# Linear attention between the projection's products, a product ring of two banks, and the output weights split in the last stage

## The chip, the cores and the metric

One core of a Trainium2 chip runs the whole program. Times are device microseconds. The kernel before was timed in three runs: median 3981.41 us, from 3966.19 to 3986.78.

## The reference, cut to what matters

Two transformer blocks on 2048 tokens of width 1024, in fp32. The change touches the second. Its input projection makes queries, keys, values and gate of a band attention (q, k, v, ag), and queries and keys, values, gate and a 16-wide low-rank factor of a gated linear attention (gqk, gv, gg, glr):

```
gate_logit = glr @ w_gla_gate + b_gla_gate
log_a = log_sigmoid(gate_logit) / 16
o = gla_chunked(gq, gk, gv, log_a)       # 4 heads, chunks of 64 tokens; exp(-|L_t - L_s|) within
                                         # a chunk, a carried state from the chunks before
gla = rmsnorm(o) * gla_norm_g * silu(gg)
mix = concat(band_attention * silu(ag), gla) @ w_out
r = alpha * h + mix
r = r + sigmoid(r @ w_ple_gate + b) * (p @ w_ple)
h = layer_norm(r)
```

## The kernel before, in words

The program is a row of stages, each with one hand-written program per engine (SyncE, GpSimd, ScalarE, VectorE, TensorE) and a barrier behind it (`stage`, line 92). Every engine, and every engine's DMA queue, works in its written order and waits on counted signals. Large products have three passes of fp32r matmuls (`products`, line 119: low x high, high x low, high x high), so each operand is split into a high part by ScalarE and a low part by VectorE (`low_part`, line 142).

`project` (line 1453) makes the projection. Half the tokens at a time, it goes through eight blocks of columns (`BLOCKS`, line 1448): 16 runs, numbered from 0, 116 products in all, one of 24 matmuls of 128x128 by 128x512 each. One generator, `order` (line 1481), gives all engines the same list: weights of the next run (four pieces, loaded through a staging ring of two by SyncE, split by ScalarE and VectorE) at the start of a run, or before its third product where the block is the first one; tiles of tokens to be turned; two steps that finish the layer norm of half the tokens (`Leaving`, line 1074: squares and a scaling on ScalarE, statistics on VectorE, a multiplication on GpSimd) at the starts of runs 1 and 2; and the products. A product lands in one of six banks (`cnt % 6`); ScalarE evicts it into one of four buffers in SBUF (`p_ring`, line 1577), and GpSimd issues its store to DRAM (line 1545).

`band_attention` (line 1643) is the next stage; the change leaves its work as it is.

`gated_linear_attention` (line 1932) is a stage of its own: eight units of 512 tokens for a pair of heads, each of four pair steps (two chunks of 64 tokens, two heads). A unit's decay comes from a logit, a log-sigmoid, a scan (VectorE), and exponentials (ScalarE). A pair step has four parts on TensorE: the weights within the chunks (eight 64x64 matmuls) and a transpose of the decayed keys (`kdT`, evicted by ScalarE); the outer products for the state (line 2276); the outputs within (line 2293) and across chunks (line 2301). VectorE carries the state. The parts of successive steps stand one behind the other in TensorE's list. Beside that, ScalarE and VectorE split the ten pieces of `w_out` and `w_ple` here, for the output block.

`output_block` (line 2308) goes through 16 tiles of 128 tokens: product with `w_out`, residual, turn, product with `w_ple` and gate product with `w_ple_gate`, layer norm, store. SyncE loads the first two tiles, then the eight pieces of `w_ple_gate` through two places of the residual ring, then the row vectors, then the third tile. TensorE turns the third mix tile ahead of the first gate product.

## Time and profile before

| | us |
|---|---|
| profiled execution | 3981.85 |
| its span, first to last instruction | 3980.1 |
| mean granted TensorE clock over the span | 0.925 |
| TensorE matmul busy | 3569.4 (90%) |
| VectorE busy | 1755.8 (44%) |
| ScalarE busy | 1067.7 (27%) |
| GpSimd busy | 498.4 (13%) |

Busy time is the sum of instruction records; matmuls are pipelined and their ends are modelled, so records overlap. The granted clock is a share of 2.4 GHz, and it has two levels, 1.2 and 2.4 GHz: 0.50 is the lower one throughout. A timeline row gives start, length, engine, source line and operands, and in brackets how long the engine had been idle and what released it. L120 to L122 are the three passes of `products`, L134 the transposes, L143 the low parts.

### The profile page before, as it was taken

To read this page: it belongs to the slowest core of one execution; us is meant where nothing else is said; L and a number is where in the kernel's file an instruction comes from. 1 tells how busy PE (TensorE), PEld (TensorE's weight loads), DVE (VectorE), ACT (ScalarE), POOL (GpSimd) and SP (SyncE) were. 2 spreads that over 40 slices of the span, in tenths; PEclk is the share of its full clock that TensorE was granted. 3 is DMA by queue.
4 is the path that set the end of the run, shared out by engine and by line. 5 is a ranking of instruction groups with operands and counts; after the bars stand their busy time and mean duration, and the time that the engine had idled before them with its cause. 6 is when DMAs were issued, how large, how long until landed. Compare 5 with 4: busy or idle time off the path is not lost. (4 is left out here: it accounts for less than half of the span.)

```text
span 3980.1 us, 42772 instructions
## 1 busy us (share of the span) xinstructions
PE 3569.4 (90%) x17428; PEld 2892.1 (73%) x17428; DVE 1755.8 (44%) x2581; ACT 1067.7 (27%) x1818; POOL 498.4 (13%) x578
## 2 busy tenths in 40 slices
PE   7955779899999998999999799999969976679997
PEld 6843458688888876888888688788859864367776
DVE  2266544444444457444444432110127755533333
ACT  3211342211111113111111132221126654322222
POOL 0046300000000001000000012000115620001111
PEclk9966989899999999999999999999979985589998
DMA  3100022511111123111111223332234322332110
GB/s 124 38 6 13 6 90 96 177 56 48 48 48 48 48 81 125 48 48 48 48 48 38 77 99 141 107 116 90 78 112 117 96 68 80 101 123 69 52 69 22
DMA packets 217956, 293.20 MB, mean 74 GB/s; under 512 B 29056, under 2 KB 158872, under 8 KB 215680
## 3 DMA queue, kind: packets, MB, share of 16 engines
q1 hardware_dynamic: 205264, 249.36, 20.6%
q0 software_dynamic: 10192, 32.71, 2.1%
q10 hardware_dynamic: 2304, 8.39, 0.5%
q8 instruction: 139, 2.28, 0.2%
q14 instruction: 57, 0.47, 0.0%
HBM read 226.13 MB, written 66.25 MB: 73 GB/s over the span
## 5 line engine op out<-in xcount | busy, mean ns | idle before, releaser
L120 PE MATMUL bank<-n_hi,gate_up_lo 128*128 128x512 f32 x1408 | 548.0, 389 | 0.2 <-DVE n_lo L143 0.2
L121 PE MATMUL bank<-n_lo,gate_up_hi 128*128 128x512 f32 x1408 | 548.0, 389 | 0.0
L122 PE MATMUL bank<-n_hi,gate_up_hi 128*128 128x512 f32 x1408 | 548.0, 389 | 0.0
L1344 DVE TENSOR_TENSOR ff_acc<-ff_acc,bank 128x1024 f32<-128x1024 f32 x352 | 418.2, 1217 | 28.8 <-PE bank L122 5.2
L1332 DVE TENSOR_TENSOR ff<-silu,bank 128x512 f32<-128x512 f32 x88 | 60.5, 687 | 624.2 <-PE bank L122 610.9
L120 PEld LDWEIGHTS bank<-n_hi,gate_up_lo 128*128 128x128 f32 x1408 | 264.3, 188 | 55.2 <-issue 0.4
L121 PEld LDWEIGHTS bank<-n_lo,gate_up_hi 128*128 128x128 f32 x1408 | 264.3, 188 | 54.9
L122 PEld LDWEIGHTS bank<-n_hi,gate_up_hi 128*128 128x128 f32 x1408 | 264.4, 188 | 54.8
L120 PE MATMUL bank<-down_hi,ff_lo 128*128 128x512 f32 x704 | 277.2, 394 | 17.0 <-DVE ff_acc L1344 8.5
L121 PE MATMUL bank<-down_lo,ff_hi 128*128 128x512 f32 x704 | 276.0, 392 | 0.0
L122 PE MATMUL bank<-down_hi,ff_hi 128*128 128x512 f32 x704 | 275.8, 392 | 0.0
L143 DVE TENSOR_TENSOR pw_lo<-pw_stage,pw_hi 128x1024 fp32r<-128x1024 f32 (+1 forms) x64 | 68.9, 1095 | 441.6 <-ACT pw_hi L1557 441.4
L120 PE MATMUL bank<-pw_hi,hT_lo 128*128 128x512 f32 x512 | 202.4, 395 | 0.3 <-DVE pw_lo L143 0.3
L121 PE MATMUL bank<-pw_lo,hT_hi 128*128 128x512 f32 x512 | 200.6, 392 | 0.0
L122 PE MATMUL bank<-pw_hi,hT_hi 128*128 128x512 f32 x512 | 200.5, 392 | 0.0
L1282 ACT ACTIVATE ff_hi<-ff 128x512 fp32r<-128x512 f32 x88 | 55.6, 632 | 483.7 <-DVE ff L1332 483.7
L1577 ACT ACTIVATE p_ring<-bank 128x512 f32<-128x512 f32 (+1 forms) x116 | 68.3, 595 | 412.1 <-PE bank L122 394.7
L1146 POOL TENSOR_TENSOR ff_acc<-ff_acc,row_lin_g 128x1024 f32<-128x1024 f32 x16 | 41.3, 2617 | 1059.1 <-ACT ff_acc L1112 1059.1
L120 PEld LDWEIGHTS bank<-down_hi,ff_lo 128*128 128x128 f32 x704 | 133.4, 189 | 45.9 <-DVE ff_acc L1344 9.2
L120 PE MATMUL bank<-hT_hi,pw_lo 128*128 128x512 f32 x416 | 161.9, 389 | 0.0
L121 PE MATMUL bank<-hT_lo,pw_hi 128*128 128x512 f32 x416 | 161.9, 389 | 0.0
L122 PE MATMUL bank<-hT_hi,pw_hi 128*128 128x512 f32 x416 | 161.9, 389 | 0.0
(355 smaller groups left out, 7205.9 us busy)
## 6 DMA issues: line engine op xcount, KB each, us to landing
pw_stage<-in_w_in SPq DMA_DIRECT2D x56, 512.0 KB, 4.3
ff_stage<-in_w_gate SPq DMA_DIRECT2D x44, 512.0 KB, 4.0
ff_stage<-in_w_up SPq DMA_DIRECT2D x44, 512.0 KB, 5.3
ff_stage<-in_w_down SPq DMA_DIRECT2D x44, 512.0 KB, 3.5
x_ring<-in_x SPq DMA_DIRECT2D x16, 512.0 KB, 3.4
x_res<-in_x SPq DMA_DIRECT2D x16, 512.0 KB, 3.4
h<-x_res ACTq DMA_DIRECT2D x16, 512.0 KB, 2.6
z<-h SPq DMA_DIRECT2D x16, 512.0 KB, 4.0
```

What stands on the lines that cost most here:

```text
L120: e.matmul(out, lhs[1], rhs[0], start=first, stop=False)
L121: e.matmul(out, lhs[0], rhs[1], start=False, stop=False)
L122: return e.matmul(out, lhs[0], rhs[0], start=False, stop=last)
L143: return e.tensor_tensor(lo, src, hi.bitcast(F32), ALU.subtract)
L1146: e.tensor_tensor(acc[:, i, :], acc[:, i, :], self.lg[:, :], ALU.mult).then_inc(*self.h_g.up())
L1282: e.activation(f_hi[:, J % 2, nh * W5:(nh + 1) * W5], ff[:, nh, :], ACT.Copy).then_inc(*f_high.up())
L1332: e.tensor_tensor(ff[:, nh, :], sil[:, nh, :], bank(2 * nh + 1), ALU.mult).then_inc(*mult.up())
L1344: e.tensor_tensor(both, both, banks[pair][:, :, :], ALU.add).then_inc(*added.up())
L1577: e.activation(o_sb[0:rows, cnt % 4, :], bank(cnt % 6)[0:rows, :], ACT.Silu if name in ("ag", "gg") else ACT.Copy, scale=scale).then_inc(* ...
```

## The change

The stage of the linear attention is gone. Its parts become entries of `order` in the projection, at product numbers that `gla_order` gives: for the first half of the tokens one pair step every 3.2 products from product 30 on, for the second one every 1.64 from 86.5 on, each step in two places (`within` of the step before and `weigh`; `across` of the step before and `carry`). The blocks of columns stand in another order, so that the operands of the linear attention come first. Its loads wait for the stores of the projection's results (`out_st`), and its buffers lie in memory that the layer norm has left. It takes five banks, one of them shared with the turned tiles, so products and logits share a ring of two; the buffers of evicted results are two as well. Units go through the first half of the tokens for both head pairs, then through the second. In the output block all 18 pieces of weights are loaded and split in the stage: eight of `w_out` ahead of the first tile, six (two of `w_ple`, four of `w_ple_gate`) after the first, four after the second; the first product, the embedding product and the first gate wait piece by piece.

The diff, cut to its core:

```diff
             p = project(c, leave)
         band_attention(c, p)
-        out_w = [c.sb(ctx, f"ow_{n}", [P, KT, D], F32R, "right") for n in ("hi", "lo")]
-        ple_w = [c.sb(ctx, f"oq_{n}", [P, 2, D], F32R, "right") for n in ("hi", "lo")]
-        gated_linear_attention(c, p, out_w, ple_w)
-        output_block(c, out_w, ple_w)
+        output_block(c)
 
 
...
-BLOCKS = (("v", 1024, W5, "tok"), ("k", 512, W5, "T"), ("q", 0, W5, "T"), ("ag", 1536, W5, "tok"),
-          ("gqk", 2048, W5, "T"), ("gv", 2560, W5, "tok"), ("glr", 3584, 16, "T"),
-          ("gg", 3072, W5, "tok"))
+BLOCKS = (("gv", 2560, W5, "tok"), ("gqk", 2048, W5, "T"), ("gg", 3072, W5, "tok"),
+          ("glr", 3584, 16, "T"), ("k", 512, W5, "T"), ("v", 1024, W5, "tok"), ("q", 0, W5, "T"),
+          ("ag", 1536, W5, "tok"))
+GLA_C = 64
+GLA_UT = 4
+GLA_UNITS = tuple((hp, 2 * half + n) for half in range(2) for hp in range(2) for n in range(2))
+GLA_M = GLA_UT * len(GLA_UNITS)
+
...
+def gla_order():
+    for half, t0, dt in ((0, 30.0, 1.6), (1, 86.5, 0.82)):
+        def turn(j):
+            return t0 + 2 * dt * j
+
+        for j in range(4 * GLA_UT + 2):
+            m = 16 * half + j
+            u, m_ = divmod(m, GLA_UT)
+            if j == 0:
+                put(t0 - 4, "fetch", u)
+                put(t0 - 3, "logit", u)
+                put(t0 - 2, "prepare", u)
+            if 1 <= j <= 16:
+                put(turn(j), "within", m - 1)
+            if j < 16:
+                put(turn(j), "weigh", m)
+                if m_ == 1 and j < 12:
+                    put(turn(j), "fetch", u + 1)
+                    put(turn(j) + dt, "logit", u + 1)
+                if m_ == 2:
+                    put(turn(j), "gate_in", u)
+                    if j < 12:
+                        put(turn(j), "prepare", u + 1)
+                if m_ == 3:
+                    put(turn(j), "gate", u)
+            if j >= 4 and m_ == 1:
+                put(turn(j), "finish", u - 1)
+            if 1 <= j <= 16:
+                put(turn(j) + dt, "across", m - 1)
+            if j < 16:
+                put(turn(j) + dt, "carry", m)
+    return at
...
-        o_sb = c.sb(st, "p_ring", [P, 4, W5])
+        o_sb = c.sb(st, "p_ring", [P, 2, W5])
...
+                    for step in steps.pop(behind[n] + m, ()):
+                        yield step
...
+        for event in order():
+            if event[0] in ("product", "logit"):
+                ring[event] = len(ring)
+        ends = [ring["product", n, n_products(n) - 1] + 1 for n in range(len(runs))]
...
+                elif what == "fetch":
+                    u, = at
+                    hp, n = GLA_UNITS[u]
+                    i, last = u % 2, behind[nb * (u // 4) + 4] - 1
+                    ts_, vs = slice(n * W5, (n + 1) * W5), slice(hp * 2 * P, (hp + 1) * 2 * P)
+                    for x in range(2):
+                        e.wait_ge(*out_st[x]((last - x) // 2 + 1))
+                    if u == 0:
+                        for x in range(HT):
+                            e.wait_ge(*leave.h2_st[x](1))
+                        e.dma_start(gn, row_source(c, "gla_g", 4 * P)).then_inc(*gain_in.up())
+                    else:
+                        e.wait_ge(*mults(5 * u))
+                        e.wait_ge(*product(ring["logit", u - 1] + 1))
+                    if u >= 2:
...
-                    e.wait_ge(*product(cnt + 1))
-                    if cnt >= 4:
-                        e.wait_ge(*out_st[cnt % 4](cnt // 4))
-                    e.activation(o_sb[0:rows, cnt % 4, :], bank(cnt % 6)[0:rows, :],
+                    e.wait_ge(*product(at_ + 1))
+                    if cnt >= 2:
+                        e.wait_ge(*out_st[cnt % 2](cnt // 2))
...
+                elif what == "logit":
+                    u, = at
+                    hp, i, at_ = GLA_UNITS[u][0], u % 2, ring["logit", u]
+                    e.wait_ge(*product(at_ + 1))
+                    if u == 0:
+                        e.wait_ge(*lr_in(1))
+                    if u >= 2:
+                        e.wait_ge(*o_mm(UT * (u - 1)))
+                        e.wait_ge(*kd_turned(UT * (u - 1)))
+                    e.activation(tmp[:, i, :], bank(at_ % 2), ACT.Identity,
+                                 bias=c.col("bgate", hp)).then_inc(*out.up())
+                    e.wait_ge(*out(at_ + 1))
+                    e.activation(eL[:, i, :], tmp[:, i, :], ACT.Abs).then_inc(*ls_step.up())
+                    e.wait_ge(*ls_step(3 * u + 1))
+                    e.activation(eL[:, i, :], eL[:, i, :], ACT.Exp, scale=-1.0).then_inc(
+                        *ls_step.up())
+                    e.wait_ge(*ls_step(3 * u + 2))
+                    e.activation(eL[:, i, :], eL[:, i, :], ACT.Ln, bias=1.0).then_inc(
+                        *ls_step.up())
...
-                    if cnt >= 6:
-                        e.wait_ge(*out(cnt - 5))
+                    if at_ >= 2:
+                        e.wait_ge(*out(at_ - 1))
...
+                elif what == "logit":
+                    u, = at
+                    hp, at_ = GLA_UNITS[u][0], ring["logit", u]
+                    e.wait_ge(*lr_in(u + 1))
+                    e.wait_ge(*gw_in(1))
+                    e.wait_ge(*out(at_ - 1))
+                    e.matmul(bank(at_ % 2), gw[:, hp * P:(hp + 1) * P], lr_[:, :], start=True,
...
+                elif what == "across":
+                    across(at[0], 0)
+                    across(at[0], 1)
+                elif what == "carry":
+                    carry(at[0], 0)
+                    carry(at[0], 1)
...
-def output_block(c, out_w, ple_w):
+def output_block(c):
...
+        pieces = ([("w_out_2", k, o_hi, o_lo) for k in range(KT)]
+                  + [("w_ple_2", k, q_hi, q_lo) for k in range(KP)]
+                  + [("w_ple_gate_2", k, g_hi, g_lo) for k in range(KT)])
+        NWP = len(pieces)
...
             fetch(0)
-            fetch(1)
-            for k in range(KT):
-                if k >= 2:
-                    e.wait_ge(*w_low(k - 1))
-                e.dma_start(r[:, 2 + k % 2, :], t["w_ple_gate_2"][0, k * P:(k + 1) * P, :]
-                            ).then_inc(*w_in[k % 2].up())
+            for j, (name, k, _, _) in enumerate(pieces):
+                if j >= 2:
+                    e.wait_ge(*w_low(j - 1))
+                e.dma_start(r[:, 2 + j % 2, :], t[name][0, k * P:(k + 1) * P, :]).then_inc(
+                    *w_in[j % 2].up())
+                if j == 1:
...
+                if n == 1:
+                    for j in range(KT + KP + 4, NWP):
+                        split(j)
...
+                if n == 0:
+                    for j in range(KT, KT + KP + 4):
+                        split(j)
...
-                        contraction(e, bank(h), [(x_hi[:, k, :], x_lo[:, k, :]) for k in range(KT)],
-                                    [(out_w[0][:, k, cs], out_w[1][:, k, cs])
-                                     for k in range(KT)]).then_inc(*wo_mm.up())
+                        for k in range(KT):
+                            if n == 0 and h == 0:
+                                e.wait_ge(*w_low(k + 1))
+                            done = products(e, bank(h), (x_hi[:, k, :], x_lo[:, k, :]),
+                                            (o_hi[:, k, cs], o_lo[:, k, cs]), k == 0, k == KT - 1)
+                        done.then_inc(*wo_mm.up())
...
+                    if m == 0:
+                        e.wait_ge(*w_low(KT + KP))
...
+                            if m == 0 and h == 0:
+                                e.wait_ge(*w_low(KT + KP + k + 1))
```

## Rows read from the trace of the kernel before

**Rows 1.** Stages: length, busy us of PE, PEld, DVE, ACT, POOL; clock, DMA, GB/s.
```profile
2247.00:2933.00 686.00, 653.38 (x2912) 541.02 (x2912) 125.46 (x145) 162.95 (x240) 84.17 (x124) 0.98 0.31 105
2933.00:3255.00 322.00, 273.41 (x2128) 256.15 (x2128) 220.60 (x496) 198.54 (x429) 150.50 (x168) 0.93 0.39 101
3255.00:3484.00 229.00, 150.57 (x1320) 84.15 (x1320) 122.59 (x320) 94.82 (x300) 21.41 (x21) 0.50 0.32 99
3484.00:3980.00 496.00, 443.46 (x2016) 362.16 (x2016) 173.24 (x312) 130.46 (x184) 76.49 (x32) 0.95 0.19 67
```

**Rows 2.** Timeline of SyncE's DMA queue, linear attention and output block: start, us, instruction.
```profile
3255.42 0.34 SPq L2009 DMA_DIRECT2D glr_sb<-p_glr  x1
...
3255.81 0.42 SPq L2010 DMA_DIRECT2D w_gg<-in_w_gla_gate  x1
...
3483.81 0.33 SPq L2345 DMA_DIRECT2D mix_ring<-mix  x1
...
3512.20 0.44 SPq L2345 DMA_DIRECT2D mix_ring<-mix  x1
```

**Rows 3.** Timeline of TensorE in the linear attention: start, us, instruction, count.
```profile
3258.89 14.02 PE L2236 MATMUL bank<-glr_sb,w_gg 16*128 16x512 f32 x16 [10.57 <-DMA w_gg<-in_w_gla_gate]
...
3331.00 0.70 PE L2276 MATMUL bank<-gv_sb,kdT 64*64 64x128 f32 x8
...
3335.21 0.71 PE L2276 MATMUL bank<-gv_sb,kdT 64*64 64x128 f32 x8
```

**Rows 4.** Waits in the linear attention: us in total, times, longest.
```profile
PEld bank L2301 <- PE bank L2293: 29.7, 64, 0.5
...
PEld bank L2276 <- issue: 9.2, 31, 1.2
```

**Rows 5.** Timeline of ScalarE in the projection; in brackets idle time before, and releaser.
```profile
2324.27 0.60 ACT L1577 ACTIVATE p_ring<-bank 128x512 f32<-128x512 f32 x1 [4.84 <-PE bank L122]
...
2324.76 2.00 ACT L1557 ACTIVATE pw_hi<-pw_stage 128x1024 fp32r<-128x1024 f32 x2
...
2338.16 1.28 ACT L1109 ACT_TABLE_LOAD   x1
...
2350.97 2.02 ACT L1577 ACTIVATE p_ring<-bank 128x512 f32<-128x512 f32 x4
...
2359.88 0.60 ACT L1577 ACTIVATE p_ring<-bank 128x512 f32<-128x512 f32 x1 [6.89 <-DMA p_k<-p_ring]
...
2378.03 1.04 ACT L1105 ACTIVATE h_junk<-ff_acc 128x1024 f32<-128x1024 f32 x1
...
2395.54 2.02 ACT L1577 ACTIVATE p_ring<-bank 128x512 f32<-128x512 f32 x4
...
2498.84 0.34 ACT L1557 ACTIVATE pw_hi<-pw_stage 128x32 fp32r<-128x32 f32 x2
...
2502.83 0.23 ACT L1557 ACTIVATE pw_hi<-pw_stage 128x32 fp32r<-128x32 f32 x1 [1.48 <-DMA pw_stage<-in_w_in]
```

**Rows 6.** Timeline of GpSimd in the projection's second and third runs.
```profile
2357.17 2.17 POOL L1545 DMA_DIRECT2D p_k<-p_ring  x4
...
2392.32 12.19 POOL L1146 TENSOR_TENSOR ff_acc<-ff_acc,row_lin_g 128x1024 f32<-128x1024 f32 x4 [23.11 <-ACT ff_acc L1112]
```

**Rows 7.** Timeline of TensorE in the projection's first run.
```profile
2291.12 1.97 PE L134 MATMUL bank<-ident,h_ring 128*128 128x128 f32 x8 [5.43 <-DMA h_ring<-h]
...
2295.45 0.44 PE L120 MATMUL bank<-pw_hi,hT_lo 128*128 128x512 f32 x1
...
2299.63 1.03 PE L134 MATMUL bank<-ident,h_ring 128*128 128x128 f32 x8
```

**Rows 8.** Timeline of ScalarE in the output block.
```profile
3493.87 1.06 ACT L2394 ACTIVATE og_hi<-r_ring 128x1024 fp32r<-128x1024 f32 x1 [3.77 <-DMA r_ring<-in_w_ple_gate]
...
3514.01 1.06 ACT L2394 ACTIVATE og_hi<-r_ring 128x1024 fp32r<-128x1024 f32 x1 [1.49 <-DMA r_ring<-in_w_ple_gate]
```

**Rows 9.** Timeline of VectorE in the output block.
```profile
3549.50 0.69 DVE L2456 TENSOR_TENSOR ple_g<-bank,row_b_ple 128x512 f32<-128x512 f32 x1 [2.63 <-PE bank L122]
```

More of the change, by code:

```diff
@@ L1543, in gpsimd @@
                         dst = p[name][cc * P:cc * P + rows, t0:t0 + W5]
-                    e.wait_ge(*out(cnt + 1))
-                    e.dma_start(dst, o_sb[0:rows, cnt % 4, :]).then_inc(*out_st[cnt % 4].up())
+                    e.wait_ge(*out(ring["product", n, m] + 1))
+                    e.dma_start(dst, o_sb[0:rows, cnt % 2, :]).then_inc(*out_st[cnt % 2].up())
+                elif what == "gate":
+                    u, = at
+                    hp = GLA_UNITS[u][0]
+                    g_ = gn[:, hp * 2 * P:(hp + 1) * 2 * P]
+                    g_ = bass.AP(tensor=g_.tensor, offset=g_.offset,
+                                 ap=[list(g_.ap[0]), [0, UT], [1, 2 * P]])
+                    if u == 0:
+                        e.wait_ge(*gain_in(1))
+                    e.wait_ge(*gg_in(u + 1))
+                    e.tensor_tensor(gate, gate, g_, ALU.mult).then_inc(*gated.up())
         def scalar(e):
@@ L1555, in scalar @@
                         if n >= 2 and piece == 0:
-                            e.wait_ge(*product(behind[n - 1]))
+                            e.wait_ge(*product(ends[n - 2]))
                         e.activation(w_hi[:, n % 2, ks, 0:w], wst[:, x, :, 0:w],
@@ L1570, in scalar @@
                     cnt = behind[n] + m
+                    at_ = ring["product", n, m]
                     name, _, w, kind = BLOCKS[runs[n][1]]
@@ new lines, in tensor, with across, carry @@
+        def tensor(e):
+            def across(m, hh):
+                i, m_, r = m // UT % 2, m % UT, slice(C * hh, C * (hh + 1))
+                e.wait_ge(*within_mm(m + 1))
+                e.wait_ge(*state_made(made[chunk(m, 1)]))
+                for x in range(2):
+                    hp, n = chunk(m, x)
+                    done = e.matmul(bank(5 + hh)[C * x:C * (x + 1), 0:P],
+                                    qf[r, i, m_ * P + C * x:m_ * P + C * (x + 1)],
+                                    state[r, hp, n % NS, :], start=False, stop=True)
+                if hh:
+                    done.then_inc(*o_mm.up())
+            def carry(m, x):
+                nonlocal steps
+                if m >= GLA_M or chunk(m, x)[1] + 1 == NCK:
+                    return
+                steps = m + 1
+                i, r = m // UT % 2, slice(C * x, C * (x + 1))
+                hp, n = chunk(m, x)
+                e.wait_ge(*kdT_out(m + 1))
+                e.wait_ge(*v_in[i](m // UT // 2 + 1))
+                if m:
+                    e.wait_ge(*state_made(carried(m - 1)))
+                if x:
+                    e.wait_ge(*kv_mm(kv_no[hp, n] - 1))
+                else:
+                    e.wait_ge(*h_low(2 * tiles))
+                for hh in range(2):
+                    done = e.matmul(bank(4)[C * hh:C * (hh + 1), x * P:(x + 1) * P],
+                                    kdT[r, C * hh:C * (hh + 1)],
+                                    v[r, i, m % UT, hh * P:(hh + 1) * P], start=True, stop=True)
+                done.then_inc(*kv_mm.up())
+            tiles = steps = 0
@@ L1611, in tensor @@
                             e.wait_ge(*h_low(2 * (r - 1) + g + 1))
-                        turns(e, bank(6 + g), [hr[:, r % 2, k * P:(k + 1) * P]
-                                               for k in range(4 * g, 4 * g + 4)],
+                        if g and steps:
+                            e.wait_ge(*state_made(carried(steps - 1)))
+                        turns(e, bank((7, 4)[g]), [hr[:, r % 2, k_ * P:(k_ + 1) * P]
+                                               for k_ in range(4 * g, 4 * g + 4)],
                               ident).then_inc(*h_turned.up())
@@ L1616, in tensor @@
                     n, m = at
-                    cnt, i = behind[n] + m, n % 2
+                    i, at_ = n % 2, ring["product", n, m]
                     half, b = runs[n]
@@ L2425, in vector, with split @@
                 half_low(x_hi, x_lo, 4 + g_, m_high, 0, g_, m_low)
-            for k in range(KT):
-                e.wait_ge(*w_high(k + 1))
-                low_part(e, g_lo[:, k, :], r[:, 2 + k % 2, :], g_hi[:, k, :]).then_inc(*w_low.up())
+            def split(j):
+                _, k, hi, lo = pieces[j]
+                e.wait_ge(*w_high(j + 1))
+                low_part(e, lo[:, k, :], r[:, 2 + j % 2, :], hi[:, k, :]).then_inc(*w_low.up())
+            for j in range(KT):
+                split(j)
             for n in range(NT + 1):
@@ L2444, in vector @@
                         "p (j c) -> p j c", j=KP), p_hi[:, :, :]).then_inc(*p_low.up())
+                if n == 1:
+                    for j in range(KT + KP + 4, NWP):
+                        split(j)
                 if n + 1 < NT:
@@ L2447, in vector @@
                         half_low(x_hi, x_lo, 4 + g_, m_high, n + 1, g_, m_low)
+                if n == 0:
+                    for j in range(KT, KT + KP + 4):
+                        split(j)
                 if n >= 1:
```

655 lines of the change are left out of this document (272 added, 383 removed).

## Prediction

> **What bounds the kernel now.** First the busy table by stage: from 2247 to 3980 us there are four stages with a barrier between them, the projection, the band attention, the gated linear attention and the output block. TensorE is busy for 653 of 686 us in the first and 443 of 496 us in the last, at granted clocks of 0.98 and 0.95; in the linear attention for 151 of 229 us, at 0.50 [rows 1]. Next the DMA queue of SyncE, which gives the length of that stage: its first load is issued at 3255.42, the first of the output block at 3483.81, so 228.4 us [rows 2]. Then TensorE's timeline inside it: a pair of chunks comes round in 4.21 us where nothing is late (3331.00 to 3335.21), all of it at 1.2 GHz [rows 3]. The waits say what else is in it: two stops a pair for its own results, 29.7 us over 64 [rows 4]. So the stage is bound by a serial chain on a half-empty TensorE, and the projection by TensorE itself: its products follow at 5.44 us, as an eviction of 0.60 with 4.84 of waiting for TensorE before it shows (2324.27) [rows 5].
>
> **The change, part by part.** *The stage goes:* -228.4 us, if every pair step finds a place between products. The step list has its last entry at product 114 of 116, so no tail is left; the store of the last 512 rows lies beside the last product.
>
> *The pair steps.* 32 steps of 20 small matmuls and one transpose now stand on the path, in two places each. The trace has them at 1.2 GHz only. Half of 4.21 is 2.1 us, and I add an estimated 0.2 us for each of two hand-overs, as a record of a product's matmul (0.44 at 2295.45 [rows 7]) lasts 0.2 longer than its place in the queue, 5.44 / 24 = 0.23: 2.5 x 32 = 80 us. Lower end: both own waits (0.46 each) fall away because a product lies between, (4.21 - 0.93) / 2 = 1.64, 52 us. Upper end: the period as it stands, 135 us. I take 80, since the stretches with dense products ran at the upper clock [rows 1].
>
> *The eight logits* (a ring place each): sixteen records in 14.02 us at 1.2 GHz [rows 3], so 0.9 us each at 2.4 GHz and 0.2 for the hand-over: 9 us. From nothing (hidden in a stall) to 14.
>
> *The ring of two banks.* Before, ScalarE could be six products late. Now product n waits for the eviction of product n-2, so ScalarE may be away for 10.9 us from the start of a run of products. It goes through one list in order. At run 1 it splits the next weights and then normalises four tiles before its first eviction: 2324.76 to 2350.97, 26.2 us [rows 5]. With 0.6 before and after, TensorE waits 26.2 + 1.2 - 10.9 = 16.5 us where it now goes on. At run 2 the next weights are the narrow ones: 4.2 us (2498.84 to 2503.06), then the same normalisation, 17.5 us (2378.03 to 2395.54) [rows 5]; 4.2 + 17.5 + 1.2 - 10.9 = 12 us. There the result buffers in SBUF, two for four, add a little: GpSimd's four multiplications from 2392.32 let the stores go only 12.2 us later, 9 us after the first evictions, and a store frees its buffer 2.7 us after its issue (2357.17 to 2359.88) [rows 5, 6], so 2 us more. Together 30 us; lower end 25, upper 40 if the stores hold the second pair of products too.
>
> *Cold restarts.* After 5.4 us of idleness TensorE's eight transposes took 1.97 us, not 1.03, and the first six matmuls until 2295.45; 4.33 us from 2291.12, against 2.2 at the upper level, so 2.1 us lost [rows 7]. Two stalls: 4 us.
>
> *Ordinary run starts.* Splitting takes 26.2 - 17.5 = 8.7 us; 8.7 + 1.2 = 9.9 against 10.9: hidden with 1 us to spare, by two products. That cover is gone where a logit takes a ring place right behind the run's first product (logits 1 and 3): product 5.4, pair step 1.2, logit 0.9 = 7.5 against 9.9, so 2.4 us each. At product 84 ScalarE has the chain of logit 4 (four passes of some 0.6, as an eviction, and a table load of 1.28 [rows 5]) before the 8.7 us of weights: 3.7 + 8.7 + 1.2 = 13.6, 3 us over. Sum 8; between 3 and 30, as each of 14 starts may lose up to 2.
>
> *Logit 4.* Its loads wait on SyncE's queue for the store of the last low-rank product, which ends just before. Eviction 0.6, store 2.7, three issues of 0.45, landing 3.1 (3255.81 to 3258.89, an upper bound [rows 2, 3]): 7.8 us of idle TensorE, and a restart, 10 us. Behind the waiting load on that queue stand the next run's weights, wanted a whole run later. Logit 0 has a product more to hide the same loads. From 4 to 14.
>
> *Waits of the tiles in run 7* for the state in their shared bank: eight times about 0.6 us, two 128-column updates of VectorE: 5 us; 0 to 8. ScalarE's and VectorE's other new work lies under products: an estimated 3 us a pair step on each, against 8.9 us (1.64 products) or more between steps. On GpSimd one multiplication of the gates a unit, 3 us like each of the four above, delays a store whose buffer is wanted 10.9 us later; on SyncE a unit's six issues stand between weights that are wanted a run later. Both nothing; if that cover fails it is the 2 us per run start above.
>
> *The output block.* It splits 18 pieces of weights, not 8, and nothing of it is hidden in another stage. Splitting runs at (3514.01 - 3493.87) / 7 = 2.88 us a piece, bound by a staging ring of two [rows 8]. Today the second half of the first gate is read by VectorE at 3549.50, 65.7 us after the stage's first load [rows 2, 9]. After: first split at +6.5 (an estimate: today +10.1, behind six loads; then behind three), the eight pieces of the output weights done at +29; the second half of the first product, partly at 1.2 GHz, until +37; second tile ready +40.5, its product until +52. The third mix tile is queued on SyncE behind all 18 pieces and three rows (today behind 8: 3512.20 [rows 2]): pieces 9 to 18 go through from +40 to +65, the tile lands at +67, and TensorE turns it before the first gate: turn 2, embedding product 5 at the lower clock, gate 11 (two products): +85.5. So +20 us; from 10 (the loads run ahead) to 29 (ten pieces end to end).
>
> **Sum**, against the profiled execution's 3981.85 us (span 3980.1), which lies 0.4 us above the median of the runs: -228.4 + 80 + 9 + 30 + 4 + 8 + 10 + 5 + 20 = -62, so 3920 us. I count differences under 0.5%, 20 us, as no change.
>
> **Rivals.**
> 1. *The small matmuls cost as much as at 1.2 GHz.* For it: nothing in the trace shows them faster, and between the transpose and the 64-row matmuls the weight load stood 9.2 us in 31 steps for no visible reason, 0.3 us each [rows 4]. Five such changes of form a step, 0.3 x 5 x 32 = 48 us in place of the 13 of hand-overs, give 3955; the full period, 3975. Against it: eight transposes between products take 1.03 us in all [rows 7]. The Trainium skill, "TensorEngine Tiling (Array Packing)", section Key Properties, says that a change of tiling mode drains the engine, and every step changes it; this is the rule behind this rival. The 0.3 us agree with it, though another cause isn't excluded.
> 2. *Slower: the clock falls and stays.* If the short stops between products and pair steps leave TensorE at 1.2 GHz in the second half's stretch (products 84 to 116, a step every 1.6 products), each product costs 24 x 0.2 = 4.8 us more: all 32 give 154 us and 4074 us. It decides from some 17 products on (82 us). For it: the same steps ran at 0.50 for 229 us with TensorE two thirds busy [rows 1], and it was low after a stop of 5.4 us [rows 7]. Against it: band attention, with small work and short stops, held 0.93 over its stage, its start included [rows 1]. The Trainium skill, "TensorE: Matmul & The Clock Gate", section "A second HAM failure mode: psum-queue depth-cycling", describes such swings from small stops at bank changes; only the 0.50 of this stage speaks for it here.
> 3. *Cheaper than counted.* Steps at 52 us, small stalls (8, 10 and 5) hidden by each other at 5 together, output 14: 228.4 - 52 - 9 - 30 - 4 - 5 - 14 = -114, 3868 us. For it: stalls give late engines time to catch up, and I added them singly.
> 4. *The steps don't fit between the products* but queue behind a late SyncE or ScalarE, and a part of the second half's 16 steps follows the last product at the old 4.2 us or more: 16 x 4.2 = 67 us, less the 40 that they would have cost inside: about 3950.
>
> **How the numbers follow.** Forecast 0.58, and 3895 to 3945 by itself; rival 1 0.14 (3945 to 3985); rival 2 0.07; rival 3 0.17 (3850 to 3895); rival 4 0.04. The range 3868 to 3972 leaves out rival 2, the top of rival 1 and half of rival 3. Faster by over 0.5% (under 3961): forecast, rivals 3 and 4, and under half of rival 1: 0.84. Within: 0.09. Slower: 0.07.
>
> **What would show it.** The projection's stage 130 to 160 us longer, with two TensorE waits of 12 to 17 us for ScalarE's evictions at its second and third runs, one of about 8 us for the low-rank load before logit 4, and a clock near 0.95. Small matmuls at about half of today's spacing. The first gate's result some 85 us after the output block's first load. Wrong if the stage at 0.50 only moves, as a clock under 0.8 in the projection, or if the two long waits are missing.

## The result, and the profile after

The changed kernel takes 3954.58 us (median of 12 runs, 3950.15 to 3971.93), the kernel before 3981.49 (12 runs); their ratio is 0.9948, 95% interval 0.993 to 0.9965. The sign and the range of the forecast hold, its size doesn't: 27 us less, not 62. The profiled execution took 3953.8 us, its span is 3952.1, 28.0 under the span before, with TensorE busy for 3511.4 us (89%), VectorE 1764.6 (45%), ScalarE 1100.9 (28%), GpSimd 497.9 (13%) and a mean granted clock of 0.943.

| us, from each stage's first load on SyncE to the next one's (the projection from its first piece of weights) | before | after | difference | forecast |
|---|---|---|---|---|
| stages ahead of the projection (unchanged code) | 2247.5 | 2232.9 | -14.5 | 0 |
| projection | 691.7 | 886.7 | +195.0 | +146 |
| band attention | 316.3 | 317.7 | +1.4 | 0 |
| linear attention | 228.4 | none | -228.4 | -228 |
| output block | 496.3 | 514.8 | +18.5 | +20 |

The first line is chance: the fourteen profiles of this study (both kernels and twelve experiments), which all have the same code there, reach the projection at 2232 to 2252 us. So stages are compared below, not only times; of the 28 us between the two profiles the change itself makes 13.5. The runs agree with that: they fall into two groups some 15 us apart (before, two of twelve near 3967 and ten from 3977 to 3987; after, eight from 3950 to 3956 and four from 3968 to 3972), and group by group the change is worth 14 and 11 us.

The busy table of the changed kernel by stage (projection, band attention, output block, and a stretch of 80 us inside the projection) answers to [rows 1]:

```profile
2233.00:3119.00 886.00, 762.06 (x4232) 600.40 (x4232) 240.34 (x488) 281.01 (x570) 104.31 (x137) 0.93 0.30 101
3119.00:3437.00 318.00, 274.26 (x2128) 256.92 (x2128) 220.90 (x496) 198.54 (x429) 150.49 (x168) 0.93 0.40 102
3437.00:3952.00 515.00, 441.87 (x2016) 362.36 (x2016) 185.54 (x322) 140.99 (x194) 76.33 (x32) 0.93 0.22 75
2540.00:2620.00 80.00, 79.36 (x479) 62.30 (x477) 18.11 (x46) 27.25 (x59) 8.93 (x13) 1.00 0.28 94
```

The stage at 0.50 is gone, and the last row, full of products and pair steps, stands at 1.00. What the steps cost there is read from TensorE's timeline: between these two rows lie three products and one pair step, and nothing waits but the step itself, 0.16 us for its own result.

```profile
2765.21 0.47 PE L1997 MATMUL bank<-ff_acc 64*64 64x64 f32 x16
...
2784.13 0.47 PE L1997 MATMUL bank<-ff_acc 64*64 64x64 f32 x16
```

18.92 - 3 x 5.44 = 2.60 us a step; a stretch of three products, a step and a logit (2593.45 to 2613.39, 19.94) is longer by 1.02. TensorE's long waits in the projection are the next rows, taken from the same timeline (in brackets the idle time before, and what ended it):

```profile
2336.85 0.79 PE L120 MATMUL bank<-hT_hi,pw_lo 128*128 128x512 f32 x1 [16.81 <-ACT p_ring L1741]
2396.87 0.80 PE L120 MATMUL bank<-pw_hi,hT_lo 128*128 128x512 f32 x1 [13.83 <-ACT p_ring L1741]
2466.50 2.07 PE L1981 MATMUL bank<-glr_sb,w_gg 16*128 16x512 f32 x2 [13.03 <-DMA glr_sb<-p_glr]
2516.91 0.79 PE L120 MATMUL bank<-pw_hi,hT_lo 128*128 128x512 f32 x1 [3.30 <-ACT p_ring L1741]
2629.78 1.11 PE L134 MATMUL bank<-ident,h_ring 128*128 128x128 f32 x4 [9.02 <-DMA h_ring<-h]
2712.33 0.77 PE L120 MATMUL bank<-pw_hi,hT_lo 128*128 128x512 f32 x1 [7.37 <-ACT p_ring L1741]
2865.48 2.07 PE L1981 MATMUL bank<-glr_sb,w_gg 16*128 16x512 f32 x2 [7.28 <-DMA glr_sb<-p_glr]
2884.23 0.50 PE L120 MATMUL bank<-hT_hi,pw_lo 128*128 128x512 f32 x1 [3.96 <-ACT p_ring L1741]
3018.38 1.12 PE L2011 MATMUL bank<-ff_acc,row_lin_b 64*64 64x128 f32 x8 [7.55 <-DVE row_lin_g L1864]
```

Three of these stand in the forecast with their cause and near their size: the two behind the normalisations and logit 4's (2865.48). The three at run starts stand in it too small: 3.30 at logit 1 and 7.37 at logit 3 at 2.4 each, 3.96 at the run that starts with product 84, at 3. The tile's 9.02 does not stand in it: the forecast had the tiles of run 7 wait for VectorE's state in their shared bank, and those waits are 1.26, 0.49 and 0.56 us; this one ends with the tile's load, for which the kernel before waited 5.85. Logit 0's 13.03 and the waits for VectorE's copies of a pair step's result (7.55, with 1.89 and 0.60) are what it missed. TensorE's idle time inside the projection grew by about 82 us (114.9 against 28.5, less the 4.8 that belong to the pair steps); the steps and logits take 83 + 8; the other 22 of the 195 are what is lost after the waits, when the first matmuls come at half speed. After the wait of 7.37 us:

```profile
2712.90 0.63 PE L121 MATMUL bank<-pw_lo,hT_hi 128*128 128x512 f32 x1
2713.32 0.63 PE L122 MATMUL bank<-pw_hi,hT_hi 128*128 128x512 f32 x1
...
2717.51 0.40 PE L120 MATMUL bank<-pw_hi,hT_lo 128*128 128x512 f32 x1
2717.74 0.39 PE L121 MATMUL bank<-pw_lo,hT_hi 128*128 128x512 f32 x1
```

Twelve matmuls follow each other at 0.43 us and then at 0.23: 12 x 0.2 = 2.4 us.

In the output block the third mixed tile is waited for as forecast, at TensorE, and VectorE reads the two halves of the first gate 85.3 and 90.7 us after the stage's first load at 3437.31 ([rows 9] for before: 65.7):

```profile
3510.78 1.97 PE L134 MATMUL bank<-ident,mix_ring 128*128 128x128 f32 x8 [19.80 <-DMA mix_ring<-mix]
```
```profile
3522.61 0.69 DVE L2492 TENSOR_TENSOR ple_g<-bank,row_b_ple 128x512 f32<-128x512 f32 x1 [8.51 <-PE bank L122]
...
3528.05 0.69 DVE L2492 TENSOR_TENSOR ple_g<-bank,row_b_ple 128x512 f32<-128x512 f32 x1 [2.64 <-PE bank L122]
```

### The profile page after: what moved, and what is told of

The parts are those of the page before. It is cut to its first block and busy times, and to the rows that moved or that the text cites. A ratio compares the mean times of both kernels' runs of the same rounds, so it can differ in the third digit from the quotient of the medians.

```text
span 3952.1 us, 42988 instructions
## 1 busy us (share of the span) xinstructions
PE 3511.4 (89%) x17428; PEld 2859.8 (72%) x17428; DVE 1764.6 (45%) x2615; ACT 1100.9 (28%) x1858; POOL 497.9 (13%) x570
```

## Experiments

Unless said otherwise, an experiment edits the changed kernel; the ratio is to runs of the kernel before taken beside it (medians from 3981.5 to 3986.8 us). "Projection" and "output" are the stage lengths of its one profile. The same code for the projection took 886.7 and 881.5 us (the changed kernel, and "third tile's load earlier"), so a difference of less than some 5 us between two profiles says nothing.

| | time, us | ratio, 95% interval | projection | output |
|---|---|---|---|---|
| before | 3981.5 | 1 | 691.7 | 496.3 |
| changed kernel | 3954.6 | 0.9948 (0.993 to 0.9965) | 886.7 | 514.8 |
| step lists later | 3954.9 | 0.9926 (0.9909 to 0.9942) | 874.6 | 515.6 |
| logit last in its slot | 3960.6 | 0.9937 (0.9921 to 0.9954) | 883.5 | 513.2 |
| six banks until logit 0 | 3933.6 | 0.9875 (0.9859 to 0.9891) | 852.4 | 515.3 |
| no linear attention | 3821.0 | 0.9579 (0.9556 to 0.9602) | 742.8 | 513.4 |
| before, with a ring of two | 4024.1 | 1.0096 (1.0081 to 1.0111) | 731.9 | 495.3 |
| VectorE's logit part later | 3957.2 | 0.9929 (0.9913 to 0.9946) | 873.8 | 513.7 |
| four edits | 3888.5 | 0.9755 (0.9739 to 0.9772) | 824.9 | 500.7 |
| third tile's load earlier | 3954.4 | 0.9917 (0.9901 to 0.9933) | 881.5 | 503.9 |
| no linear attention, narrow run sixth | 3826.5 (one run) | | 761.0 | 513.7 |
| the same, copies moved | 3798.7 (one run) | | 733.4 | 513.0 |
| weights spread | 3910.0 | 0.9818 (0.9792 to 0.9844) | 829.7 | 515.0 |
| four edits and weights spread | 3851.2 | 0.9674 (0.9651 to 0.9697) | 784.1 | 500.3 |

**Step lists later.**

```diff
-    for half, t0, dt in ((0, 30.0, 1.6), (1, 86.5, 0.82)):
+    for half, t0, dt in ((0, 32.0, 1.6), (1, 88.5, 0.78)):
```

> Both halves of the step list start two products later (32 and 88.5, the second at a step of 0.78 products), so that logits 0 and 4 have two products more for their loads and logits 1, 2 and 3 fall behind products that are not the first of a run. Theory A (the forecast failed on what stands in front of late items in the in-order queues: SyncE's for logit 0 and 4, ScalarE's at logits 1 and 3): of the waits of TensorE in the changed kernel's projection 13.0 shrinks to 2, 7.3 and 7.4 and 3.3 go, with four restarts of about 2 us: 29 + 8 = 37 us less, about 3917 us; the pair steps keep their 2.3 us each. Theory B (the pair steps and their changes of form cost more than counted, stalls only take turns): the waits move to the next late item, 3945 to 3955 us.

The projection lost 12.1 us, a third of what theory A said. The waits of logits 1, 3 and 4 went. But in place of logit 0's 13.03 a product at the same point waited for an eviction, and the waits for VectorE's copies grew from 10.0 to 20.7 us, the tile's from 9.0 to 12.2. So logit 0's loads are not the cause of their wait; something at that point is late anyway.

```profile
2468.01 0.80 PE L120 MATMUL bank<-hT_hi,pw_lo 128*128 128x512 f32 x1 [11.43 <-ACT p_ring L1741]
...
2959.04 1.11 PE L2011 MATMUL bank<-ff_acc,row_lin_b 64*64 64x128 f32 x8 [7.55 <-DVE row_lin_g L1864]
```

**Logit last in its slot.** The entry of the next unit's logit is put into the step list behind those of the pair step's second part.

> In its slot the logit of the next unit comes behind the pair step's second part instead of ahead of it, so VectorE copies the step's result before it goes into the logit's chain. Theory A: the waits of TensorE for VectorE's chain (7.5 and 1.9 us at logits 6 and 7) go with two restarts of about 2 us: 13 us less, about 3942 us. Theory B: TensorE waits for the next of the chain instead, 3950 to 3955 us.

3.2 us, not 13, and less than two profiles of the same code differ by: the waits for the copies fell to 4.8 us, and the next step's first matmuls waited 2.0 for VectorE instead. Nearer to B.

**Six banks until logit 0.**

```diff
+        def ring_bank(at_):
+            return bank((0, 1, 2, 3, 5, 6)[at_ % 6] if at_ < wide else at_ % 2)
...
-                    if at_ >= 2:
+                    if at_ >= wide:
                         e.wait_ge(*out(at_ - 1))
+                    elif at_ >= 6:
+                        e.wait_ge(*out(at_ - 5))
```

> Until logit 0 the products go through six banks (four of those that the pair steps use later are empty until then), from there on through two; the two result buffers in SBUF stay. If the ring alone makes the two waits behind the normalisations (16.8 and 13.8 us), they go with two restarts of 2 us: 35 us less, but logit 0, whose loads hang on SyncE's queue and the normalisation's stores and not on TensorE, then comes earlier against them and gives back up to as much: 3920 if it gives back nothing, 3945 if its wait grows from 13 to 38. Rival (the two result buffers in SBUF hold the evictions as well, their stores being late behind GpSimd's multiplications): the waits only move by a few products, 3950 to 3955.

34.3 us off the projection: both waits behind the normalisations are gone, and the forecast's 34 for them was right. The two result buffers hold TensorE up nowhere there. Logit 0 still waits 11.0, neither 13 + 25 nor 0, so its wait is tied to ScalarE, VectorE and SyncE at the fifth run, not to a time.

**No linear attention.** The step list is empty.

> The linear attention is left out of the projection: no loads, logits, pair steps or stores of it, and its half of the mixed rows is filled by two copies inside DRAM of another block of the same size. What stays of the change is the ring of two and the output block. Theory A: 32 pair steps at 2.34 and eight logits at 1.05 are 83 us, their waits (13.0, 9.0, 7.5, 7.4, 7.3, 4.0, 3.3, 1.9) 53, some seven restarts 14: 150 us less, about 3805 us. As the forecast counted it (80 + 9 + 5 + 8 + 10): 112 less, 3843. Theory B (pair steps dearer than counted, at 3.5 us or more): over 190 us less, under 3765.

143.9 us off the projection, close to the 150 of theory A and 32 over the forecast's own count; theory B is out. And the third wait is there without any logit. SyncE's queue, ScalarE and TensorE in this kernel:

```profile
2464.25 3.73 SPq L1156 DMA_DIRECT2D h<-ff_acc  x4
2468.02 1.85 SPq L1619 DMA_DIRECT2D pw_stage<-in_w_in  x2
```
```profile
2474.76 1.06 ACT L1726 ACTIVATE pw_hi<-pw_stage 128x1024 fp32r<-128x1024 f32 x1 [11.14 <-DMA pw_stage<-in_w_in]
```
```profile
2484.67 0.79 PE L120 MATMUL bank<-hT_hi,pw_lo 128*128 128x512 f32 x1 [10.35 <-ACT p_ring L1747]
```

The stores of the four normalised tiles wait for VectorE's last additions and hold the loads of the fifth run's weights behind them; ScalarE is 11.14 us idle for those with the fifth run's first evictions queued behind, while the narrow run covers only two products. In the changed kernel the same happens at 2443.36 (stores), 2447.13 (loads) and 2453.75 (ScalarE, 10.99 idle), and the loads of logit 0 come still behind, at 2459.46.

**Before, with a ring of two.** In the kernel before, banks and result buffers of the products become two, nothing else.

> The kernel before with nothing changed but the product ring: two banks and two result buffers in SBUF. Its projection took 691.7 us. The kernel without the linear attention in the projection took 742.8, with three waits for evictions (16.8, 14.8, 10.4). Theory A: the ring makes the first two wherever the normalisation stands (31 us and two restarts of 2, +35, stage 727, time about 4016 us), and the third comes from the new order of the blocks, in which the narrow run with its two products follows right behind the normalisation, so it is missing here. Rival: the third is the ring's too, behind whatever run is third: +51, stage 743, about 4030 us.

731.9: +40.2, with waits of 16.92 and 17.46 us and no third. Theory A, 5 over its number, since here the weights behind the second normalisation are wide.

**VectorE's logit part later.** VectorE's part becomes an event of its own, a slot later:

```diff
                 if m_ == 2:
                     put(turn(j), "gate_in", u)
                     if j < 12:
-                        put(turn(j), "prepare", u + 1)
+                        put(turn(j), "decay", u + 1)
...
+                if m_ == 2 and j < 12:
+                    put(turn(j) + dt, "prepare", u + 1)
```

> VectorE's part of a logit (log-sigmoid, running sum, differences) comes in the slot after ScalarE's part, and the preparation half a slot behind that, so that VectorE no longer stands behind ScalarE's chain with the pair step's copies queued behind it. Theory A (in-order VectorE behind ScalarE's table loads and passes): the waits of 7.5, 1.9 and 0.6 us for VectorE's copies go with two restarts: projection 886.7 to about 873. Rival (the dense second half is short of VectorE or ScalarE in sum, so a wait only moves, as it did when the logit was put last in its slot, 883.5): 880 to 887.

873.8: theory A's number, partly by luck. The waits of 7.5 and 1.9 are gone, and 0.6 us of waiting for copies is left. But a new wait of 5.98 us (unit 4's preparation) gave more than half of that back, and waits that the edit was not meant for got shorter, the tile's from 9.0 to 5.8 and the one at the run start at product 84 from 4.0 to 1.3.

**Four edits.**

> Four changes at once: six banks until logit 0; step lists from products 34 (step 1.65) and 88 (0.81), so that the six banks reach over the start of the fifth run and no logit stands at a run's start; VectorE's part of a logit one slot later; the first two tiles of the second half loaded ahead of that run's weights; and in the output block the third tile of the mixed rows loaded behind ten pieces of weights in place of eighteen. If the waits are each by itself (theory A): of the projection's 886.7 go 34 (the six banks, measured), 13 and a restart (start of the fifth run), 11 (run starts), 7 and a restart (logit 4), 10 (VectorE) and 9 (tile) with four more restarts: about 790; output block 514.8 to about 500; time about 3840 us. Theory B (waits take each other's place): projection 840 to 855, about 3905 us.

824.9 and 3888.5 us, between the two. What was left: 2.3 and 2.8 us for evictions, 4.9 at a tile, and 6.9, 5.0, 6.5 and 1.3 for VectorE's copies. At one of those VectorE stands in the middle of a set of weights with the copy behind it: a gap of 3.63 us for ScalarE, which waits for a piece's load, then the copy that TensorE waits 6.90 us for.

```profile
2872.14 1.23 DVE L143 TENSOR_TENSOR pw_lo<-pw_stage,pw_hi 128x1024 fp32r<-128x1024 f32 x1 [3.63 <-ACT pw_hi L1733]
2874.37 1.23 DVE L143 TENSOR_TENSOR pw_lo<-pw_stage,pw_hi 128x1024 fp32r<-128x1024 f32 x1 [1.00 <-ACT pw_hi L1733]
2875.51 0.48 DVE L1877 COPY row_lin_g<-bank 128x128 f32<-128x128 f32 x2
```
```profile
2876.14 1.12 PE L2026 MATMUL bank<-ff_acc,row_lin_b 64*64 64x128 f32 x8 [6.90 <-DVE row_lin_g L1877]
```

**Third tile's load earlier.**

```diff
                 if j == 1:
                     fetch(1)
+                if j == KT + KP:
+                    fetch_mix(2)
```

> Only the output block is changed: the third tile of the mixed rows is loaded behind ten pieces of weights, not eighteen. In the changed kernel TensorE waits 19.8 us for it (3510.78), 73 us after the stage's first load, while the last piece is through at about +65. If that wait is the whole of what the split of eighteen pieces costs (18.5 us more than before), the stage falls from 514.8 to about 500, as the gate then waits for its pieces until +65 in place of +76; 12 to 19 us less, about 3940 us. Rival (the ten pieces, split between the first products, are the cost): TensorE waits for pieces in place of the tile, under 5 us less.

The output block fell by 10.9 us to 503.9: the larger part of the 18.5, a little under theory A's 12 to 19. A wait of 5.3 us for VectorE, ahead of the embedding's first product, is new. The 7.6 us that are left are the price of splitting ten more pieces in the stage, less what quicker tiles give back (last section); no run tells the two apart.

**No linear attention, narrow run sixth,** in two forms. In the first the two copies that stand for the missing rows were in the way, as the second expectation says, so it decides nothing.

```diff
-          ("glr", 3584, 16, "T"), ("k", 512, W5, "T"), ("v", 1024, W5, "tok"), ("q", 0, W5, "T"),
+          ("k", 512, W5, "T"), ("v", 1024, W5, "tok"), ("glr", 3584, 16, "T"), ("q", 0, W5, "T"),
```

> The kernel without linear attention in the projection (its half of the mixed rows again filled by two copies of another block), with one more edit: the narrow block comes sixth and not fourth. That kernel took 742.8 us for the projection, with waits for evictions of 16.8, 14.8 and 10.4 us, the last at the start of the fifth run; the kernel before with the ring of two alone took 731.9, with 16.9 and 17.5. Theory A (the third wait comes from the narrow run standing right behind the two normalisations): the waits are 16.9 and 17.5 and no third, 729 to 733 us. Rival (it comes from the ring of two wherever a narrow run of two products stands): a wait of 8 to 13 us at the start of the seventh run, 740 to 745 us.

> As the last kernel without linear attention and with the narrow block sixth, but the two copies that fill the mixed rows are issued two runs earlier and wait only for their own block: in the last kernel they stood on SyncE's queue between the two sets of weights around the narrow run and waited for that run's own stores, which by itself makes the waits of 13.3 and 12.4 us. Theory A (the third wait, 10.4 us in the fourth-place order, comes from SyncE's queue: the stores of the four normalised tiles wait there for VectorE's last addition, and the weights behind them are wanted after two products): with the narrow run away from those stores no wait over 2 us is left behind it; two waits of 17 and 18, 729 to 734 us. Rival (two sets of weights in two products are enough for a wait): 8 us or more after each narrow run, 740 us or more.

The first: 761.0, waits of 16.8, 18.5, 13.3 and 12.4. The second: 733.4, waits of 16.9 and 18.4, and behind the two narrow runs 1.18 and 0.67. Theory A: two sets of weights in two products are no stop by themselves; with the stores ahead of them on SyncE's queue they are. The order of the blocks costs 742.8 - 733.4 = 9.4 us, by one profile of each.

```profile
2546.60 0.50 PE L120 MATMUL bank<-hT_hi,pw_lo 128*128 128x512 f32 x1 [1.18 <-ACT p_ring L1747]
```

**Weights spread,** in the changed kernel and on top of the four edits. Loads and splits become events of one piece:

```diff
+                    if spread and n + 1 < len(runs):
+                        piece = m - 2 if b == 0 else m
+                        if 1 <= piece <= 4:
+                            yield "weights", n + 1, piece - 1
+                        if 0 <= piece <= 3:
+                            yield "load", n + 1, piece
```

> The changed kernel with one edit: the four pieces of the next run's weights are loaded and split one behind each of the run's first products (in the first run of a half from its third), not all at once ahead of the run. Only behind the narrow run, which has two products, they stay together. Theory A (ScalarE and VectorE are away for a whole set of weights, 8.7 us and more where a piece's load is late, and that is what the run starts, the second half's first tiles and part of VectorE's late copies wait for): the waits of 3.3, 7.4, 0.8 and 4.0 us at run starts go, those behind the normalisations shrink from 16.8 and 13.8 to about 8 and 9.6, those for VectorE halve; with some six restarts of 2.2: projection 886.7 to about 840. Rival (the waits come from the logits' and SyncE's order alone): 875 to 887.

829.7, 57.0 us off the projection by this edit alone, 10 more than theory A said. No run start waits any more, and the waits behind the normalisations are 7.7 and 9.1. Left, by TensorE's waits (total, times, longest):

```profile
PE bank L120 <- ACT p_ring L1749: 16.8, 2, 9.1
PE bank L2019 <- DVE row_lin_g L1872: 13.8, 4, 7.5
PE bank L1989 <- DMA glr_sb<-p_glr: 13.3, 2, 7.9
```

TensorE's waits in the projection fell by 46 us in all. They are shorter by 15.5 us at run starts, 13.8 behind the normalisations, 8.2 at the tiles of run 7, 7.7 at logit 0, and 5.5 at a tile at the stage's start, for which the kernel before waits as well (5.43 [rows 7]); in the changed kernel its row is

```profile
2276.02 1.97 PE L134 MATMUL bank<-ident,h_ring 128*128 128x128 f32 x8 [5.52 <-DMA h_ring<-h]
```

In one thing theory A was wrong: the waits for VectorE's copies did not halve but grew, from 10.0 to 13.8 us.

> The kernel of four edits (3888 us, projection 824.9) with the weights spread as well. It still waits 2.3 and 2.8 us for evictions, 4.9 for VectorE at a tile, and 6.9, 5.0, 6.5 and 1.3 for VectorE's copies, 30 us, with some six restarts. Theory A: two thirds go, projection about 800, time about 3863 us. Rival (the late copies wait for the store of the unit before, since its rows have one buffer, and for the Sqrt in ScalarE's order): 815 to 825, 3880 to 3890 us.

784.1 and 3851.2 us, 16 under theory A; the fastest of the kernels that do all the work, 3.3% under the kernel before. Its busy table, projection and output block:

```profile
2247.00:3031.00 784.00, 740.69 (x4232) 587.71 (x4232) 245.95 (x488) 283.89 (x574) 106.33 (x137) 0.98 0.34 114
3350.00:3850.00 500.00, 442.09 (x2016) 362.37 (x2016) 185.37 (x322) 140.78 (x194) 76.33 (x32) 0.94 0.23 77
```

The projection is 92.4 us longer than before, and 32 pair steps at 2.6 and eight logits at 1.02 are 91, so on balance nothing else is left of its cost, and the clock is back at 0.98. It is a balance: 9 us of new waits remain (the longest 4.92, for a copy of VectorE's), and as much is gone of what the kernel before waits for itself, 5.43 for a tile at the stage's start and 3.35 of 5.85 for one in run 7.

## Why the prediction was right in sign and wrong in size

| term, us | forecast | measured |
|---|---|---|
| pair steps | 80 | 32 x 2.6 = 83 |
| logits | 9 | 8 x 1.02 = 8 |
| ring behind the normalisations | 30 | 16.8 + 13.8 = 31 |
| logit 4 (without its restart) | 8 | 7.3 |
| tiles in run 7 | 5 | 5.5 (2.3 for VectorE's state; for a load 9.0, less 5.85 before) |
| ordinary run starts | 8 | 3.3 + 7.4 + 0.8 + 4.0 = 15.5 |
| logit 0, start of the fifth run | 0 | 13.0 |
| VectorE's copies | 0 | 10.0 |
| cold restarts | 6 | 22 |
| output block | 20 | 18.5 |

**What held.** The pair steps, of which only the lower clock was known, came within 4%, the logits within a microsecond. So did the sum of the two long waits behind the normalisations, and logit 4's wait came to half a microsecond. The output block's cause was right (the third tile's load), its 18.5 for 20 partly luck: the first gate came at 90.7 us for 85.5, and the tiles behind it came round some 5.5 us quicker than before, which the forecast did not have. The 5.5 for 5 at the tiles of run 7 is luck altogether, as only 2.3 of it are the forecast's wait. Rival 1 is out: 2.60 a step is 0.5 over half of 4.21, or 0.96 over the 1.64 that is left without the step's own waits, so five changes of form cost 0.1 to 0.2 us each, the hand-overs to the products included. The Trainium skill, "TensorEngine Tiling (Array Packing)", section Key Properties, has the engine drained at each change of tiling mode; the runs agree with a drain of at most that size. Rival 2 is out: stretches of products and steps stand at 1.00, and the projection's 0.93 comes from waits and restarts, as 0.98 without them shows. In the changed kernel's projection the clock fell behind ten waits, the shortest of 1.89 us, and not at each change of bank. The Trainium skill, "TensorE: Matmul & The Clock Gate", section "A second HAM failure mode: psum-queue depth-cycling", tells of swings from small stops at bank changes; the 80 us at 1.00 show none. Rivals 3 and 4 did not occur.

**What failed: the step that took the in-order lists as covered.** The forecast costed ScalarE's absence at a run start as the 8.7 us that a set takes when its first two pieces are there ("hidden with 1 us to spare"), SyncE's new issues and GpSimd's as nothing, and VectorE's work by its mean, 3 us against 8.9. In the trace that it read, SyncE loads the first two pieces of a set a run ahead, right behind the set before (at 2463.63, two pieces), and ScalarE meets a gap only within a set (3.96 us ahead of 2461.28, then 1.12). In the changed kernel SyncE stops in its list at a store until VectorE has done the step before. The set behind that store is loaded when it is already wanted, two pieces at a time, so ScalarE and VectorE stand still at its start and again inside it, with evictions and copies behind them, and a ring of two passes that on to TensorE. At logit 3 all of it can be seen: store at 2696.48, weights right behind it, ScalarE idle 4.19 ahead of the set and 3.44 within it, TensorE 7.37.

```profile
2696.48 0.37 SPq L1666 DMA_DIRECT2D mix<-row_lin_g  x1
2696.89 1.28 SPq L1619 DMA_DIRECT2D pw_stage<-in_w_in  x2
```
```profile
2702.12 1.06 ACT L1720 ACTIVATE pw_hi<-pw_stage 128x1024 fp32r<-128x1024 f32 x1 [4.19 <-DMA pw_stage<-in_w_in]
2703.45 1.06 ACT L1720 ACTIVATE pw_hi<-pw_stage 128x1024 fp32r<-128x1024 f32 x1 [0.27 <-DMA pw_stage<-in_w_in]
2707.95 1.06 ACT L1720 ACTIVATE pw_hi<-pw_stage 128x1024 fp32r<-128x1024 f32 x1 [3.44 <-DMA pw_stage<-in_w_in]
```

That the lumps make the waits at run starts, the tile's and more than half of logit 0's is shown by the spread weights (57.0 us, which takes in about 14 of the forecast's own waits behind the normalisations and 5.5 that the kernel before has too); what the stores on SyncE's queue do, by the narrow run away from them (9.4). How the 57 divide between SyncE, ScalarE and VectorE is open, as the edit moves work on all three. VectorE's late copies in the changed kernel have another cause: they stayed with the weights spread (13.8 us) and fell to 0.6 when VectorE's part of a logit stood a slot later, so it was VectorE standing behind ScalarE's chain of the logit. Ahead of the wait of 7.55 us VectorE is idle 7.20 for that chain, which takes ScalarE 5.2 us with two table loads of 1.28, where the forecast had 3.7 with one; the copy comes behind VectorE's own part.

```profile
3014.95 0.69 DVE L1826 SCALAR_TENSOR_TENSOR ff_acc<-ff_acc 128x512 f32<-128x512 f32 x1 [7.20 <-ACT ff_acc L1761]
...
3017.75 0.48 DVE L1864 COPY row_lin_g<-bank 128x128 f32<-128x128 f32 x2
```

"Logit 0 has a product more to hide the same loads" was wrong by 13.0, for a wait that has little to do with those loads; that the new order of the blocks puts the narrow run right behind those stores was not costed at all. In the sum, logit 0 (13.0 for 0), VectorE's copies (10.0 for 0), the run starts (15.5 for 8) and the restarts (22 for 6) make 46 of the 48 us by which the forecast was off.

**The restarts** followed from it: the forecast counted three, the trace has ten waits that are followed by slow matmuls, one of them the tile's, which has its like before. The 22 us are the rest of a sum. Counted in the trace, the 512-column matmuls behind these waits that follow each other at over 0.36 us in place of 0.23 lose 18 us (1.3 behind the tile's wait before), and a logit among them takes 2.07 in place of 1.12. No experiment varied the restarts alone, and their length is partly chance: behind the wait of 3.30 us 13 matmuls were slow here and 6 in "third tile's load earlier", which has the same projection; behind the one of 1.89 us five and none, as the first row after each shows. Such differences make 3.9 of the 5 us between these two projections.

```profile
2966.36 0.95 PE L2011 MATMUL bank<-ff_acc,row_lin_b 64*64 64x128 f32 x8 [1.89 <-DVE row_lin_g L1864]
```
```profile
2978.64 0.65 PE L2011 MATMUL bank<-ff_acc,row_lin_b 64*64 64x128 f32 x8 [1.89 <-DVE row_lin_g L1864]
```

**The chance part.** Of the 27 us between the medians a part lies ahead of the change, as 14.5 of the 28.0 between the two profiles do; by the stages the change is worth 13.5 us, and the forecast's error on it 48.

## What to carry to other kernels

When work is threaded through a loop of another engine, price the arithmetic by its spacing, as here, but go through each in-order list at the places where it waits: a store that waits for a computation holds every load behind it. Work that was harmless in one lump behind a deep ring (here a set of weights split at once) becomes a stop when the ring shrinks; spread it in pieces first, which here was worth more than any other single edit. A sum of waits read one by one is a poor forecast of what an edit gives, and it errs both ways: the step lists gave 12 of 37 us and the four edits 62 of 97, but the spread weights 57 of 47.

## What was not expected of the hardware

The same code ran 14.5 us longer or shorter in one stage far ahead of the change. In the stretch from 350 to 375 us TensorE's granted clock (the third column from the right) is 0.50 in the kernel before and 0.96 in the changed one:

```profile
350.00:375.00 25.00, 23.63 (x65) 12.34 (x61) 10.87 (x26) 3.05 (x6) 11.51 (x17) 0.50 0.00 1
```
```profile
350.00:375.00 25.00, 21.91 (x107) 13.06 (x108) 16.52 (x36) 6.39 (x14) 16.72 (x25) 0.96 0.00 1
```

The fourteen profiles part in the same way: in the four with 0.94 to 0.97 there the projection starts at 2232 to 2234 us, in the ten with 0.50 to 0.55, the kernel of four edits and weights spread among them, at 2243 to 2252. Why the clock differs is open. And in the output block a tile comes round every 27.55 us in the changed kernel (3569.23 to 3596.78) against 27.95 before (3563.44 to 3591.39), some 5.5 us over the stage, which makes up most of the difference between a first gate that is 25.0 us later and a stage that is 18.5 longer; the reason was not looked for.
